# Modulation vectors by row sums instead of TensorE products, and some inverses and sigmoids taken off VectorE, in a two-layer decoder trunk with expert retrieval

**Profile.** The page is one execution under the profiler, slowest core; times in us unless marked ns, Lnnn a source line. Parts: engine busy times, 40 slices in busy tenths (PEclk is TensorE's granted clock), DMA queues, the critical chain, the costliest instruction groups (busy, mean ns, idle before and its releaser), DMA issues. The chain is left out here.

```text
span 3643.9 us, 33366 instructions
## 1 busy us (share of the span) xinstructions
PE 2371.7 (65%) x11718; PEld 1358.3 (37%) x11718; DVE 2068.4 (57%) x4330; ACT 347.6 (10%) x657; POOL 2325.5 (64%) x2069
## 2 busy tenths in 40 slices
PE   8999747677704787389665677499883650372076
PEld 6878535443601156233561156233471110010011
DVE  2723897632799058921779348841679739506900
ACT  2211001110100021110110021111110000000000
POOL 0200467857757777667776777657676777777775
PEclk9999978799857998589787998679887985696599
DMA  5356998889979999889999999869899999999999
GB/s 197 100 178 205 377 389 311 294 312 409 387 276 323 408 353 409 301 333 409 353 396 339 388 344 405 297 244 409 321 384 358 370 410 410 408 409 409 409 409 360
DMA packets 347176, 1257.35 MB, mean 345 GB/s; under 512 B 38272, under 2 KB 40576, under 8 KB 347024
## 3 DMA queue, kind: packets, MB, share of 16 engines
q0 software_dynamic: 294912, 1073.87, 76.6%
q1 hardware_dynamic: 52112, 181.47, 13.7%
HBM read 1253.09 MB, written 2.10 MB: 344 GB/s over the span
## 5 line engine op out<-in xcount | busy, mean ns | idle before, releaser
L1491 POOL DMA_INDIRECT ring<-in_u,idx x1024 | 1261.8, 1232 | 736.5 <-issue 275.5
L815 DVE CUSTOM_DVE_ANT_0 ring<-ring,htok 128x1024 f32<-128x1024 f32 x1024 | 1224.5, 1223 | 639.7 <-DMA ring<-in_u,idx 621.6
L317 PE MATMUL acc<-ring,spread 128*32 128x512 f32 x4096 | 935.8, 614 | 631.4 <-DMA ring<-in_v,idx_by_k 617.4
L1491 POOL DMA_INDIRECT ring<-in_v,idx_by_k x1024 | 1018.1, 994 | 421.4 <-issue 248.5
L317 PEld LDWEIGHTS acc<-ring,spread 128*32 128x32 f32 x4096 | 217.9, 111 | 1251.7 <-issue 1228.8
L403 PE MATMUL bank<-hT,wring 128*128 128x256 f32 x2048 | 457.9, 386 | 9.9 <-ACT tmp L1288 9.9
L403 PEld LDWEIGHTS bank<-hT,wring 128*128 128x128 f32 x2048 | 398.0, 195 | 67.3 <-issue 12.2
L428 PE MATMUL bank<-wring,cpad 128*8 128x128 f32 x1792 | 207.4, 275 | 46.7 <-DMA wring<-in_wt 35.7
L1145 DVE TENSOR_REDUCE f_nm<-bank 128x1 f32<-128x128 f32 (+3 forms) x64 | 31.4, 491 | 316.8 <-PE bank L652 316.8
L428 PEld LDWEIGHTS bank<-wring,cpad 128*8 128x8 f32 x1792 | 158.5, 90 | 95.1 <-issue 60.3
L331 PE MATMUL bank<-const,acts 128*128 128x128 f32 x8 | 3.5, 444 | 221.6 <-DVE acts L822 221.6
(11 more groups left out here) (163 smaller groups left out, 2114.3 us busy)
## 6 DMA issues: line engine op xcount, KB each, us to landing
wring<-in_wt SPq DMA_DIRECT2D x336, 512.0 KB, 6.6
ring<-in_u,idx POOLq DMA_INDIRECT x1024, 10.1
ring<-in_v,idx_by_k POOLq DMA_INDIRECT x1024, 8.0
xT<-in_xt SPq DMA_DIRECT2D x1, 2048.0 KB, 11.3
out_xt<-xT SPq DMA_DIRECT2D x2, 1024.0 KB, 10.5
tmp<-in_masks SPq DMA_DIRECT2D x1, 512.0 KB, 12.1
const<-in_consts SPq DMA_DIRECT2D x1, 328.0 KB, 6.7
wsmall<-in_small SPq DMA_DIRECT2D x1, 128.0 KB, 10.8
```

What stands on the lines that cost most here:

```text
L317: mm = pe.matmul(acc[g * QUAD:(g + 1) * QUAD, c], spread[:, g, t * QUAD:(t + 1) * QUAD], ring[:, slot_of(s, i), 512 * c:512 * (c + 1)], st ...
L815: dve.tensor_tensor_reduce(u, u, htok[:, b // TBH % 2, b % TBH], 1.0, 0.0, ALU.mult, ALU.add, dots[:, b % 2, k:k + 1]).then_inc(sem["dot_r ...
L1491: pool.indirect_dma_start(ring[:, slot_of(s, i)], None, table, bass.IndirectOffsetOnAxis(ap=rows, axis=0))\
```

**Starting point.**

- median of 3 runs: 3641.47 us (3639.44 to 3649.44)
- profiled execution: 3645.97 us, span 3643.9 us
- busy: TensorE, VectorE, ScalarE, GpSimd: 2371.7, 2068.4, 347.6, 2325.5 us
- DMA: 1257.35 MB, mean 345 GB/s; gathers (software queue) 1073.87 MB, other 181.47 MB
- dot products on VectorE: x1024, 1223 ns each
- modulation matmuls (L428): x1792, 207.4 us busy
- reciprocals for FoX's sigmoid (L1172): x16, 1753 ns each
- DMA of a weight tile: 512.0 KB, 6.6 us to landing
- first gather: about 374 us after the start

**Computes.**

```python
def adaln(x, shift, scale):
    return _rms(x) * (1.0 + scale) + shift

# gla_mixer, after the attention
    o = rmsnorm_gain(o, o_norm) * jax.nn.silu(g)          # norm over 256 values of each of 4 heads
    return o.reshape(B, S, GLA_DV) @ w_out

# fox_shared_kv and fox_mixer
    k = rmsnorm_gain(k.reshape(B, S, 16, 64), k_norm)     # norm over 64 values of each of 16 heads
    q = rmsnorm_gain(q.reshape(B, S, 16, 64), q_norm)
    o = softmax_attention(q, k, v, cum) * jax.nn.sigmoid(g)
    return o @ w_out

def peer_ffn(h, w_q, sub_keys, u_tab, v_tab):             # for each block of 128 tokens
    ...                                                   # top 16 of 2 x 128 keys, 8 heads: idx, gate
    a = gelu(einsum('td,thkd->thk', xb, u_tab[idx]))
    return einsum('thk,thkd->td', gate * a, v_tab[idx])

for layer in range(2):
    if layer == 1:
        kv_shift, kv_scale = split(c @ kv_mod_w + kv_mod_b, 2)        # 1024 x 2048
        shared = fox_shared_kv(adaln(x, kv_shift, kv_scale), ...)
    mod = c @ mod_w[layer] + mod_b[layer]                 # 1024 x 6144
    sh1, sc1, g1, sh2, sc2, g2 = split(mod, 6)
    x = x + g1 * mixer(adaln(x, sh1, sc1))
    x = x + g2 * peer_ffn(adaln(x, sh2, sc2))
```

**Change tried.**

- The 112 tiles are laid out the other way: a tile now has 128 outputs in the partitions and 1024 inputs along the row. It is multiplied by `c`, copied to all partitions, and summed along the row. The tiles are loaded into the gathers' ring before any gather runs. For 64 of them VectorE multiplies and sums in one instruction (eight slots); for 48 of them GpSimd multiplies, ScalarE sums by a copy with an accumulator, and ScalarE issues the load of the slot (four slots). TensorE has no modulation products any more. All 112 are loaded before the first gather, which waits for them.
- The norms of GLA's output and of FoX's keys and queries: the sum over a head is now a row of a 4- or 16-partition tile (matmuls with a column that picks the head), ScalarE takes the root and VectorE the reciprocal there, and TensorE spreads the inverse to the partitions. VectorE multiplies out of PSUM.
- Silu and sigmoid are one ScalarE instruction each.
- Where the 72 tiles stood on TensorE, it now goes straight through the first 48 steps of the gathers.

```diff
+DVE_SLOTS, POOL_SLOTS = 8, 4
+BY_POOL = 48
+MODS_DVE = [*range(40), *range(40 + BY_POOL, NMOD)]
+MODS_POOL = [*range(40, 40 + BY_POOL)]
+
+MODS_AFTER = {5: (24, 25), 6: (26, 27), 7: (28, 29), 8: (30, 31), **{9 + i: (32 + i,) for i in range(4)},
+              **{14 + i: (36 + i,) for i in range(8)}, **{24 + i: (44 + i,) for i in range(8)},
...
-            def mods(name, b, first, count, at=0):
-
-
-                if not at:
-                    bank(name, b)
-                j0 = len(order_of_tiles)
-                order_of_tiles.extend(range(first, first + count))
-                with pe.Fori(0, count // MR) as i:
-                    for r in range(MR):
-                        slot = (j0 + r) % WR
-                        pe.wait_ge(w_ready[slot], i * (16 * MR // WR) + 16 * ((j0 + r) // WR + 1))
-                        pe.nop(nofuse=True)
-                        for c in range(DC):
-                            mm = pe.matmul(banks[b][0:MR, bass.ds(i * P + at, P)], cpad[:, c, MR - 1 - r:2 * MR - 1 - r],
-                                           wring[:, slot, c], start=r == 0 and c == 0,
-                                           stop=r == MR - 1 and c == DC - 1)
-                            if c == 0:
-                                mm.then_inc(sem["tile_started"], 1)
-                        mm.then_inc(sem["mod_tiles"], 1)
-                position[name] = begun[0]
...
-                if g == 0:
-                    mods("mod.1", 3, 16, 16)
                 fill_gap(1)
                 pe.wait_ge(sem["sqo_ready"], g + 1)
+                b = bank(f"mso{g}", 0)
+                for c in range(DC):
+                    h = c // 2
+                    mm = pe.matmul(b[0:GLA_H, 0:HALF], pick4[:, GLA_H - 1 - h:2 * GLA_H - 1 - h], g_sq[:, c],
+                                   start=c == 0, stop=c == DC - 1)
+                done(mm, f"mso{g}")
+                fill_gap(1)
+                pe.wait_ge(sem["rno_ready"], g + 1)
                 for half in range(2):
-                    name = f"mso{g}.{half}"
+                    name = f"rmso{g}.{half}"
                     b = bank(name, half)
                     for h in (2 * half, 2 * half + 1):
-                        for vc in range(2):
-                            mm = pe.matmul(b[:, (h % 2) * HALF:(h % 2 + 1) * HALF], ones, g_sq[:, 2 * h + vc],
-                                           start=vc == 0, stop=vc == 1)
+                        mm = pe.matmul(b[:, (h % 2) * HALF:(h % 2 + 1) * HALF], ident[0:GLA_H, h:h + 1].to_broadcast([GLA_H, P]),
+                                       g_rs, start=True, stop=True)
                     done(mm, name)
-                if g == 0:
-                    mods("mod.1", 3, 32, MR, 2 * P)
-                    mod_columns(1, 24)
-                fill_gap(3)
+                fill_gap(2)
...
 
                     open_block()
-                    mods("mod.2a", 4, 40, MR)
-                    for n in range(8):
-                        mods("mod.2b" if n < 4 else "mod.2c", 4 + n // 4, 48 + MR * n, MR, n % 4 * P)
-                        if n >= 2:
-                            fill_gap(5)
+                    fill_gap(48)
...
+                def norm_sum(what, n):
+
+                    pe.wait_ge(sem["fsq_ready"], 2 * hf + n + 1)
+                    b = bank(f"fms{hf}.{what}", 2)
+                    for c in range(DC):
+                        mm = pe.matmul(b[0:FOX_H, 0:HALF], pick16[:, FOX_H - 2 - 2 * c:2 * FOX_H - 2 - 2 * c], f_sq[:, c],
+                                       start=c == 0, stop=c == DC - 1)
+                    done(mm, f"fms{hf}.{what}")
+
+                def norm_spread(what, n):
+
+                    pe.wait_ge(sem["frn_ready"], 2 * hf + n + 1)
+                    for pair in range(DC // 2):
+                        name = f"fr{hf}.{what}{pair}"
+                        b = bank(name, 2 + pair % 2)
                         for m in range(2):
-                            mm = pe.matmul(b[:, m * HALF:(m + 1) * HALF], blockdiag, f_sq[:, 2 * half + m],
-                                           start=True, stop=True)
+                            c = 2 * pair + m
+                            for h in (2 * c, 2 * c + 1):
+                                pb = FOX_HD * (h % 2)
+                                mm = pe.matmul(b[pb:pb + FOX_HD, m * HALF:(m + 1) * HALF],
...
-            mods("mod.0", 3, 0, 16)
-            mod_columns(0, 16)
             for q, stages in PLAN:
...
+            def mods(d):
+
+                if d >= DVE_SLOTS:
+                    sp.wait_ge(sem["mod_used"], d - DVE_SLOTS + 1)
+                sp.dma_start(ring[:, d % DVE_SLOTS], mt[MODS_DVE[d]]).then_inc(m_ready[d % DVE_SLOTS], 16)
+
...
-            sp.dma_start(const[:], consts).then_inc(sem["const_loaded"], 16)
-            sp.dma_start(xT[:], xt.rearrange("(c p) t -> p c t", p=P)).then_inc(sem["x_loaded"], 16)
+                weights(j)
             sp.dma_start(view(tmp, 7168, 8 * P), masks).then_inc(sem["mask_loaded"], 16)
             sp.dma_start(wsmall[:].rearrange("p a c n -> p (a c n)"), small).then_inc(sem["small_loaded"], 16)
             sp.dma_start(wg2[:], wgate).then_inc(sem["small_loaded"], 16)
-
-            at = WR
+            for i in range(POOL_SLOTS):
+                sp.dma_start(ring[:, DVE_SLOTS + i], mt[MODS_POOL[i]]).then_inc(m_ready[DVE_SLOTS + i], 16)
+            for d in range(2 * DVE_SLOTS, 3 * DVE_SLOTS):
+                mods(d)
+            at = max(MODS_AFTER) + 1
+            for j in range(WR, at):
+                weights(j)
+                for d in MODS_AFTER.get(j, ()):
+                    mods(d)
...
+            def mods(count):
+
+                for d in range(mods_done[0], mods_done[0] + count):
+                    slot = d % DVE_SLOTS
+                    dve.wait_ge(m_ready[slot], 16 * (d // DVE_SLOTS + 1))
+                    w, j = ring[:, slot], MODS_DVE[d]
+                    dve.tensor_tensor_reduce(w, w, c_row, 1.0, 0.0, ALU.mult, ALU.add, mod[:, j:j + 1])\
+                       .then_inc(sem["mod_used"], 1)
+                mods_done[0] += count
+
+            def mod_batch(first, count):
+
+                dve.wait_ge(sem["mod_used"], mods_done[0])
+                if first + count > MODS_POOL[0]:
+                    dve.wait_ge(sem["mod_summed"], BY_POOL)
                 at = slice(first, first + count)
-                link(dve.tensor_tensor(mod[:, at], banks[3][:, 0:count], col[:, COL_MODB + first:COL_MODB + first + count],
-                                       ALU.add))
-                link(dve.tensor_scalar(mod1[:, at], mod[:, at], 1.0, None, ALU.add))
-                dve.sem_inc(bank_taken[3], 1)
...
-
-            def add_residual(l, hf, names, gate_at, signal):
+                if n == 0:
+                    mods(10)
+                    dve.wait_ge(sem["col_loaded"], 16)
+                    mod_batch(0, 16)
+                    mods(2)
+                if key == ("route", 0, 0):
+                    mods(12)
...
-                def silu(pair):
-
-                    dve.wait_ge(sem["silu_exp"], 4 * g + pair + 1)
-                    two = g_g[:, 2 * pair:2 * pair + 2]
-                    link(dve.tensor_scalar(g_sig, g_sig, 1.0, None, ALU.add))
-                    link(dve.reciprocal(g_sig, g_sig))
-                    dve.tensor_tensor(two, two, g_sig, ALU.mult).then_inc(sem["silu_done"], 1)
...
+                full(dve, f"mso{g}")
+                freed(dve.tensor_scalar(g_rs, bank_of(f"mso{g}")[0:GLA_H, 0:HALF], 1.0 / GLA_HV, EPS, ALU.mult, ALU.add),
+                      f"mso{g}")
+                dve.drain().then_inc(sem["mso_ready"], 1)
+                dve.wait_ge(sem["rmso_ready"], g + 1)
+                dve.reciprocal(g_rs, g_rs).then_inc(sem["rno_ready"], 1)
+                catch_up(here[0] + 1)
+                ov = g_o.rearrange("p (h v) t -> p h v t", h=GLA_H)
                 for half in range(2):
-                    name = f"mso{g}.{half}"
+                    name = f"rmso{g}.{half}"
                     full(dve, name)
-                    freed(dve.tensor_scalar(g_rs[:, 2 * half:2 * half + 2], bank_of(name)[:].rearrange("p (a b) -> p a b", a=2),
-                                            1.0 / GLA_HV, EPS, ALU.mult, ALU.add), name)
-                dve.drain().then_inc(sem["mso_ready"], 1)
-                catch_up(here[0] + 1)
-                dve.wait_ge(sem["rmso_ready"], g + 1)
-                link(dve.reciprocal(g_rs, g_rs))
-                ov = g_o.rearrange("p (h v) t -> p h v t", h=GLA_H)
+                    two = ov[:, 2 * half:2 * half + 2]
+                    freed(dve.tensor_tensor(two, two, bank_of(name)[:].rearrange("p (h o t) -> p h o t", h=2, o=1)
+                                            .to_broadcast([P, 2, 2, HALF]), ALU.mult), name)
+                taken(dve, f"rmso{g}.1")
                 sv = g_g.rearrange("p (h v) t -> p h v t", h=GLA_H)
-                for vc in range(2):
```

(141 more changed lines are left out.)

142 lines of the change are left out of this document (67 added, 75 removed).

**Predicted.** Up to the first gather a chain mostly ended by TensorE was taken to bound the kernel, then DMA bandwidth where VectorE and the mixer's chain allow. Gains of 35 + 50 + 35 = 120 us gave 3520 us, range 3450 to 3585.

**Outcome.** Faster: a run takes 3.5% less time than it did.

The changed kernel took 3515.7 us, median of 3 runs (3503.38 to 3524.07), against 3641.47 us: a ratio over the runs of 0.9646, 95% interval 0.9595 to 0.9697, or 129 us at 3641 (the two medians differ by 126). The profiled execution took 3524.07 us with a span of 3522.3 us.

A forecast was written before the change was run, and what follows sets the result against it.

The forecast's parts named there:

- its three terms: Gains claimed: 35 us before the first gather, 50 us from modulation tiles leaving full DMA, 35 us in the FoX stages.
- The front would lose TensorE's modulation products: Before the first gather: products leave TensorE's chain, norm steps and VectorE row sums take part back; 35 us gained in all.
- The start would give back 8 to 10 us: Kernel start: 30 us of products become 11 MB of loads and sixteen row sums, partly behind the loads; 8 to 10 us.
- 50 tiles in a saturated stretch: From 374 to 502 us, DMA full: 26 MB or 64 us of tiles move to the front; 50 us expected back.
- TensorE also reaches the next mixer earlier: Behind the first gather: offsets part of what VectorE, 84% busy, holds back; counted within the 50 us, no own size.
- FoX would give back 35 us of 80: FoX stages: VectorE loses eight reciprocals of 6.55 us and sixteen of 1.75 us; 35 of 80 us counted.
- the term for VectorE's relief: FoX stages: the 35 us counted for reciprocals that VectorE loses.
- The strongest way to the other side: Front: 48 GpSimd multiplications contending with VectorE, and a four-slot ring, make the first gather 100 us late: 3660 us; slower 0.04.
- The sum: Whole kernel: 35 + 50 + 35 = 120 us gained, giving 3520 us.

**Why the forecast time was right and most of its reasons were not.**

The prediction said 3520 us and the kernel took 3516. That was luck: of its three terms one had the wrong sign, one the wrong cause, and two effects of the change were not in it at all. The main causes of the measured 129 us are two: 18 more steps of gathered rows were put ahead of the next mixer, which alone, with every tile in its old place, made the kernel before 51 us faster; and the ring that the gathers write came to start elsewhere in SBUF, which alone gave 44 us in the kernel before and about 20 in the changed one.

Below, the front is the time up to the first gather; the first stretch runs from there until the second half of the tokens is routed; two FoX stretches and a last one follow. In the traces before and after, the front took 383 and 396 us, the first stretch 918 and 841, the FoX stretches 824 and 783, 853 and 826, the last one 667 and 676. What each part gave, in microseconds of the 3641 before:

- **Gather steps brought forward: 51 us** (with 18 more steps in the kernel before, ratio 0.9860, 0.9809 to 0.9912). The largest single reading, though its interval takes in the next one. The change replaced 30 steps among the tiles' products by 48 in a row. VectorE had begun 104 dot products, not 68, when TensorE began the next mixer's projections; the first gather of the second table, which TensorE uses up, was issued at 649 us instead of 675, and GpSimd's wait for TensorE in the first stretch fell from 49 to 14 us. That this wait fell because these gathers meet less of the mixer is a reading of those numbers and was not tested apart; nor was the changed kernel run with 30 steps.
- **The gathers' ring moved to a multiple of 256 bytes: 44 us in the kernel before, about 20 in the changed one.** Nobody's intention: the constants and other tiles ahead of the ring changed size. With 160 unused bytes ahead of the ring and nothing else, the kernel before was 44 us faster (ratio 0.9878, 0.9850 to 0.9907). The changed kernel with its constants widened in SBUF, which puts the ring back to 96 bytes past a multiple of 256, had the ratio 0.9705 (0.9663 to 0.9747); widened in HBM, where the ring stays, it had 0.9653 (0.9611 to 0.9694). The rate in saturated stretches was 409 and 420 GB/s, in every trace according to the ring's place. Why the changed kernel gained less than half of what the kernel before did stays open.
- **Silu and sigmoid off VectorE: 31 us** (alone in the kernel before, ratio 0.9916, 0.9888 to 0.9945), most of it in the FoX stretches, where GpSimd's gathers wait for VectorE's dot products: 69.5 us in the first of the two before, 54.0 with silu and sigmoid changed alone.
- **The norms' inverses: 6 us, give or take 16**, a difference and not a run: norms, silu and sigmoid together gave 81 us with the ring moved, less 44, less 31. By the traces' FoX stretches they are 14 us (68 less 26 for the ring less 28 for silu and sigmoid). The FoX stages' 52 us of reciprocals became 7, and little of that is seen in the time.
- **Moving the tiles: about 0.** The tiles' move, which brought its 48 steps along, gave 38 us; the 48 steps without the move gave 51. The intervals overlap (0.9876 to 0.9916 and 0.9809 to 0.9912), so a loss of 13 us is not shown, but a large gain is excluded. The traces show both sides of it: the first stretch took 857 us with the move and 877 without, and the first gather came at 409 us and at 384.

The two halves of the change, each alone on the kernel before (the tiles with their 48 steps 38 us, the norms, silu and sigmoid with the ring 81), make 119 of the 129 us. The finer parts add up to 132 us with the ring at 44 and to 108 with it at 20.

Point by point:

- *The front would lose TensorE's modulation products (30 us at the start, 16 and 12 us and more further on) and give back 35 us.* It became 13 us longer; with the tiles moved alone, 26 us. The step that failed is that VectorE's row sums would take only part of what TensorE's products left free. They stand in VectorE's program order ahead of work that the chain needs: twelve of them between the gates' scan and the attention's first level, eight of them waiting 0.2 to 2.8 us for their loads, so that VectorE starts the first level at 101.7 us instead of 72.0 and TensorE at 108.9 instead of 93.4; eight more hold a product that TensorE needs from 176 to 192.7 us, while TensorE idles 16 us. Only behind that, up to the output projection, did the vanished products pay, 21 us. Four of those eight row sums ran beside GpSimd's multiplications and took 2.1 to 3.35 us instead of 1.22. The Trainium skill, SBUF — State Buffer, section "SBUF: two separate sides", has VectorE instructions with two SBUF inputs and GpSimd's that read SBUF hold one shared port pair exclusively; the trace agrees, 1.22 us alone and 3.35 us beside GpSimd's of 3.3 us. The prediction saw this contention and used it only for a case on the other side.
- *The start would give back 8 to 10 us.* The way was right, the size a little short: ScalarE begins the first normed values at 37.0 instead of 50.7 us.
- *50 tiles in a saturated stretch are 26 MB or 64 us, of which 50 come back.* The first stretch gave back 77 us, but with all 72 tiles left out the kernel gained only 22 us, and with only their loads left out 19. The step that failed is the reading of "DMA full" as "DMA binds". VectorE was 95% busy in a window of 50 us there (47.3 us, DMA at 409 GB/s), and with the tiles left out it took over at once: 49.7 of 50 us, with DMA at 209 GB/s. The changed kernel shows the same window, 49.7 of 50 us at 206 GB/s.
- *TensorE also reaches the next mixer earlier.* It began its projections at 593 us instead of 545 (35 us later counted from the first gather), as VectorE's 36 further dot products now come first; the stretch became shorter for all that.
- *FoX would give back 35 us of 80.* The two stretches gave back 67 us; 26 of them are the ring's place and 28 silu and sigmoid, which leaves 14 for the norms. So the term for VectorE's relief was near the 42 measured (28 and 14, from single traces), and the rest was the ring, which was not in the prediction.
- *The strongest way to the other side, a first gather 100 us late for GpSimd's multiplications and a ring of four slots.* It came 13 us late. GpSimd's last multiplication was done at about 339 us, 57 us before the first index was there.
- *The sum.* A front too optimistic by 48 us, a first stretch too low by 27 and FoX too low by 32 cancelled to 11; the last stretch, where nothing was forecast, lost 9 more in that trace.

A right total is no evidence for the terms. Here only single changes to one part at a time told them apart.

**What to carry to other kernels.**

Where an in-order engine interleaves transfers' steps with compute, the number of steps ahead of a stage is a tuning knob of its own; vary it alone before crediting a larger change that happens to move it. Before counting bytes taken out of a saturated window as time, look at the next busiest engine of that window: here it was at 95%, and 5% was what it had left to give, not the bytes' share. And look at where the target of the heaviest transfers starts in SBUF whenever a tile ahead of it changes size: 160 bytes were worth 1.2% here.

**What was not expected of the hardware.**

- A gather of rows of 4096 bytes into a ring that starts at a multiple of 256 bytes ran at 420 GB/s in saturated stretches, and at 409 GB/s into one that starts 96 bytes past it, in every trace of this case. Over all 20 us windows from 400 us on in which the DMA engines' busy share was 1.02 or more, the means were 418.3 GB/s in the kernel before with 160 unused bytes ahead of the ring and 409.1 without, a factor of 1.022, and the kernel before had 1960 us of such windows: 1960 x 0.022 = 43 us, which is what the 160 bytes gave. In the changed kernel the same estimate is 1640 x 0.022 = 36 us, and the ring's place was worth about 20. The median time from issue to landing of a gather of the first table was 7.6 to 7.9 us in the four kernels with the ring at a multiple of 256 and 9.1 to 10.3 in the seven others. The Trainium skill, DMA: Bandwidth & Descriptors, section "How a descriptor splits into AXI transactions", has the first transaction of a descriptor that does not start at a multiple of 256 bytes read from the boundary below, and the bytes before the start cost beats of 32 bytes; carried over to the side that is written, an estimate from that page is (4096 + 96) / 4096 = 1.023. The runs agree with it in size, 1.022; that this is the mechanism is not shown. No start other than these two was run, so whether the step is 256 bytes, or 128 or 64, is open too.
- VectorE's reciprocal took 1735 ns on 16 partitions of 256 elements, 1741 on 4 and 1753 on 128, and 6548 ns on 128 partitions of 1024. For these sizes its time goes by the elements in a partition and not by the number of partitions, 6.8 and 6.4 ns for each element, over five times the 1.2 ns of a multiplication.
- VectorE's and GpSimd's operations with two inputs of 1024 elements took 1.22 and 2.35 us alone and 3.3 to 3.4 us each when side by side: together hardly more is done than one after the other.
